# SSD norm sums in the state product's PSUM bank, and attention's reciprocal roots written to PSUM

## What was changed

The SSD norm's sums and roots move from bank 5 to columns 0 to 255 of bank 6. The scores of the next block are issued before the output of this one, the sum follows the wait for the addition of the state product, and VectorE scales after it has taken the block's output. The state product of a block waits for the scaling of the norm tile before. In attention, ScalarE's Exp writes the reciprocal roots over the sums in PSUM, and VectorE's product reads them there; the sum of squares waits until the product of two units before has been made.

```diff
@@ -800,10 +800,8 @@
         sq, _ = nsum[(l, i)]
         nt = s_norm_tiles(l)[i][1] * 128
         pe.wait_ge(*at("s_sq", l, i))
-        if i > 0:
-            pe.wait_ge(*at("s_fin", l, i - 1))
         for m in range(4):
-            mm = pe.matmul(ps[5][:, 256:256 + nt], lhsT=ones_b, rhs=sq[:, m, :], start=m == 0, stop=m == 3)
+            mm = pe.matmul(ps[6][:, 0:nt], lhsT=ones_b, rhs=sq[:, m, :], start=m == 0, stop=m == 3)
         mm.then_inc(*sig("s_sm", l, i))
 
     def s_order(l):
@@ -859,10 +857,12 @@
                 pe_s_L(pe, l, n + 1, 1, rev[n + 1])
                 if n > 0:
                     pe.wait_ge(*at("s_H", l, 1, n - 1))
+                if n - 4 in ends:
+                    pe.wait_ge(*at("s_fin", l, ends[n - 4]))
                 pe_s_dH(pe, l, 1, n, c, ps[6], 256, xwb)
             pe.wait_ge(*at("s_PT", l, n))
-            if n - 3 in ends:
-                pe_s_sum(pe, l, ends[n - 3])
+            if n + 1 < NB:
+                pe_s_S(pe, l, n + 1, rev[n + 1])
             pe.wait_ge(*at("s_Cw", l, n))
             if n > 0:
                 pe.wait_ge(*at("s_hc", l, n - 1))
@@ -870,13 +870,15 @@
                 pe.wait_ge(*at("s_u", l, n - 1))
             else:
                 pe.wait_ge(*at("s_hb", l, 0, NB - 2))
+            if n - 3 in ends:
+                if n + 1 < NB:
+                    pe.wait_ge(*at("s_H", l, 1, n))
+                pe_s_sum(pe, l, ends[n - 3])
             pe_s_y(pe, l, n, c)
-            if n + 1 < NB:
-                if n - 3 in ends:
-                    pe.wait_ge(*at("s_fin", l, ends[n - 3]))
-                pe_s_S(pe, l, n + 1, rev[n + 1])
         for n in (NB - 3, NB - 2, NB - 1):
             if n in ends:
+                if n - 2 in ends:
+                    pe.wait_ge(*at("s_fin", l, ends[n - 2]))
                 pe_s_sum(pe, l, ends[n])
 
     def keys_of(tb):
@@ -921,7 +923,7 @@
         n = TILES[a_units(l)[u][0]][1]
         pe.wait_ge(*at("a_sq", l, u))
         if u >= 2:
-            pe.wait_ge(*at("a_ln", l, u - 2))
+            pe.wait_ge(*at("a_fin", l, u - 2))
         pe.matmul(ps[4 + u % 2][:, 0:n], lhsT=bones[:], rhs=asq[u % 2][:, 0:n], start=True, stop=True).then_inc(*sig("a_ss", l, u))
 
     def pe_a_v(pe, l, ti):
@@ -1373,7 +1375,7 @@
         dve.wait_ge(*at("s_rs", l, i))
         for m in range(4):
             o_ = yT[:, 4 + m, b0 * 128:(b0 + nb) * 128]
-            fin = dve.scalar_tensor_tensor(out=o_, in0=ps[5][:, 256:256 + nb * 128], scalar=convp[:, 28 + m:29 + m], in1=o_, op0=ALU.mult, op1=ALU.mult)
+            fin = dve.scalar_tensor_tensor(out=o_, in0=ps[6][:, 0:nb * 128], scalar=convp[:, 28 + m:29 + m], in1=o_, op0=ALU.mult, op1=ALU.mult)
         fin.then_inc(*sig("s_fin", l, i))
 
     def dve_ssd(dve, l):
@@ -1419,9 +1421,9 @@
             if n + 1 < NB:
                 dve_s_H(dve, l, 1, n, ps[6], 256)
                 dve_s_Cw(dve, l, n + 1, rev[n + 1])
+            dve_s_u(dve, l, n, c)
             if n - 3 in ends:
                 dve_s_fin(dve, l, ends[n - 3])
-            dve_s_u(dve, l, n, c)
             if n + 1 < NB:
                 dve_s_PT(dve, l, n + 1)
         for n in (NB - 3, NB - 2, NB - 1):
@@ -1434,7 +1436,7 @@
         out = kTa[:, s0:s0 + n] if f == 0 else qTa[:, f - 1, s0:s0 + n]
         if ti > 0:
             dve.wait_ge(*at("a_t", l, u))
-        dve.tensor_tensor(out=out, in0=(at1[u % 2] if ti > 0 else aq[u % 3])[:, 0:n], in1=ars[u % 2][:, 0:n], op=ALU.mult)._wait_ge(*at("a_rs", l, u)).then_inc(*sig("a_fin", l, u))
+        dve.tensor_tensor(out=out, in0=(at1[u % 2] if ti > 0 else aq[u % 3])[:, 0:n], in1=ps[4 + u % 2][:, 0:n], op=ALU.mult)._wait_ge(*at("a_rs", l, u)).then_inc(*sig("a_fin", l, u))
 
     def dve_a_v(dve, l, ti):
         s0, n, _ = TILES[ti]
@@ -1768,8 +1770,8 @@
     def act_s_rs(act, l, i):
         nt = s_norm_tiles(l)[i][1] * 128
         rs = nsum[(l, i)][1]
-        act.activation(out=rs[:], in_=ps[5][:, 256:256 + nt], func=AF.Ln, bias=EPS, scale=1.0 / 512)._wait_ge(*at("s_sm", l, i)).then_inc(*sig("s_ln", l, i))
-        act.activation(out=ps[5][:, 256:256 + nt], in_=rs[:], func=AF.Exp, scale=-0.5)._wait_ge(*at("s_ln", l, i)).then_inc(*sig("s_rs", l, i))
+        act.activation(out=rs[:], in_=ps[6][:, 0:nt], func=AF.Ln, bias=EPS, scale=1.0 / 512)._wait_ge(*at("s_sm", l, i)).then_inc(*sig("s_ln", l, i))
+        act.activation(out=ps[6][:, 0:nt], in_=rs[:], func=AF.Exp, scale=-0.5)._wait_ge(*at("s_ln", l, i)).then_inc(*sig("s_rs", l, i))
 
     def act_ssd(act, l):
         rev, off, ends = s_order(l)
@@ -1810,9 +1812,9 @@
     def act_a_rs(act, l, u):
         n = TILES[a_units(l)[u][0]][1]
         if u >= 2:
-            act.wait_ge(*at("a_fin", l, u - 2))
+            act.wait_ge(*at("a_rs", l, u - 2))
         act.activation(out=ars[u % 2][:, 0:n], in_=ps[4 + u % 2][:, 0:n], func=AF.Ln, bias=64 * EPS, scale=1.0)._wait_ge(*at("a_ss", l, u)).then_inc(*sig("a_ln", l, u))
-        act.activation(out=ars[u % 2][:, 0:n], in_=ars[u % 2][:, 0:n], func=AF.Exp, scale=-0.5)._wait_ge(*at("a_ln", l, u)).then_inc(*sig("a_rs", l, u))
+        act.activation(out=ps[4 + u % 2][:, 0:n], in_=ars[u % 2][:, 0:n], func=AF.Exp, scale=-0.5)._wait_ge(*at("a_ln", l, u)).then_inc(*sig("a_rs", l, u))
 
     def act_a_dr(act, l, qi):
         act.activation(out=den[qi % 2][:], in_=den[qi % 2][:], func=AF.Ln)._wait_ge(*at("a_da", l, qi, 1)).then_inc(*sig("a_dl", l, qi))
```

## The program it belongs to

```python
def rms_norm(x, g):
    xf = x.astype(jnp.float32)
    y = xf * lax.rsqrt(jnp.mean(xf * xf, axis=-1, keepdims=True) + EPS)
    return (y * g.astype(jnp.float32)).astype(x.dtype)

# SSD, for each chunk of a direction
    h_new = jnp.exp(a_end)[..., None, None] * h + jnp.einsum('bhs,bhsp,bhsn->bhpn', w, xc, bc)
    scores = jnp.einsum('bhtn,bhsn->bhts', cc, bc) * seg * dtc[..., None, :]
    y = (jnp.einsum('bhts,bhsp->bhtp', scores, xc)
         + jnp.exp(acum)[..., None] * jnp.einsum('bhtn,bhpn->bhtp', cc, h))
# SSD, at the end: sum of both directions, skip, gate, norm over the width of 512
    y = (y + d_skip.astype(f32)[:, None] * xs).reshape(bsz, n, SSD_WIDTH)
    return rms_norm(y * jax.nn.silu(p['ssd_z'].astype(f32)), norm_g).astype(p['ssd_z'].dtype)

# attention: norm over the 64 of a head, then rope
    ql = axial_rope(rms_norm(pl['att_q'].reshape(bsz, n, ATT_Q_HEADS, dh), qn_g), rows, cols)
    kl = axial_rope(rms_norm(pl['att_k'].reshape(bsz, n, ATT_KV_HEADS, dh), kn_g), rows, cols)
```

## Baseline

| what | value |
|---|---|
| time, median of 3 runs | 3025.25 us |
| lowest, highest | 2826.53, 3125.41 us |
| profiled execution's own time | 2837.55 us |
| its span, slowest core (core 5) | 2836.0 us |
| spans of the eight cores | 2813.4 to 2836.0 us |
| granted TensorE clock, median of each die | 0.936, 0.932 |
| TensorE matmul busy | 2378.6 us (84%) |
| VectorE busy | 1621.7 us (57%) |
| ScalarE busy | 1265.8 us (45%) |
| GpSimd busy | 633.6 us (22%) |

### Its profile

The page is one execution under the profiler, slowest core; times in us unless marked ns, Lnnn a source line. Parts: engine busy times, 40 slices in busy tenths (PEclk is TensorE's granted clock), DMA queues, the critical chain, the costliest instruction groups (busy, mean ns, idle before and its releaser), DMA issues.

```text
span 2836.0 us, 42287 instructions; the slowest of 8 cores (2813.4 to 2836.0 us)
## 1 busy us (share of the span) xinstructions
PE 2378.6 (84%) x14602; PEld 1211.4 (43%) x14602; DVE 1621.7 (57%) x2784; ACT 1265.8 (45%) x2306; POOL 633.6 (22%) x606
## 2 busy tenths in 40 slices
PE   3788868777678999999995977687776799999998
PEld 3434655434124445554442445453331144444444
DVE  1344877656733566566655437776575445666665
ACT  3554765565683521111135547645557824111112
POOL 1022542555600000000000323425564000000000
PEclk7778989888899999999997989898888999999999
DMA  9440950003305435543402203200033051221202
GB/s 200 165 59 13 93 46 1 9 1 46 45 1 148 54 58 86 74 57 49 61 30 92 37 12 24 16 1 8 1 45 45 1 150 29 45 45 30 45 16 119
DMA packets 167099, 145.76 MB, mean 51 GB/s; under 512 B 59052, under 2 KB 145196, under 8 KB 166640
## 3 DMA queue, kind: packets, MB, share of 16 engines
q0 software_dynamic: 140976, 83.56, 23.5%
q1 hardware_dynamic: 25920, 59.49, 6.2%
HBM read 200.37 MB, written 26.21 MB: 80 GB/s over the span
## 4 chain that ended last, share of the span: by engine, by line
PE 59%; DVE 11%; issue 11%; ACT 9%; POOL 5%; DMA 3%; DVEq 0%; POOLq 0%; ACTq 0%; SPq 0%
PE ps L1018 16%; PE ps L1005 15%; PE ps L987 6%; PE ps L736 4%; PE ps L485 4%; ACT X_PTa L1841 2%; PE ps L956 2%; POOL X_at L1948 2%; DMA Y_wm<-w_mod 1%; DVE Ym_mPT L1290 1%; PE ps L420 1%; DVE W_ntmp L1134 1%; PE ps L630 1%; DVE X_mh L1304 1%; ACT H_hT L1588 1%
## 5 line engine op out<-in xcount | busy, mean ns | idle before, releaser
L1018 PE MATMUL ps<-Y_hid,Y_yT 128*128 128x512 bf16 (+1 forms) x2304 | 494.4, 371 | 20.9 <-DVE X_xT L1525 20.9
L1868 ACT ACTIVATE Y_rl<-ps 128x512 f32<-128x512 f32 (+1 forms) x288 | 164.2, 573 | 716.8 <-PE ps L1005 704.4
L1005 PE MATMUL ps<-H_hT,Y_yT 128*128 128x512 bf16 (+1 forms) x2304 | 481.7, 367 | 2.3 <-DVE X_xT L1484 2.3
L1525 DVE SCALAR_TENSOR_TENSOR X_xT<-ps,C_modp,X_xT 128x512 f32<-128x512 f32 (+1 forms) x576 | 405.4, 720 | 70.6 <-PE ps L1018 34.3
L1507 DVE TENSOR_TENSOR Y_hid<-Y_rl 128x512 bf16<-128x512 f32 (+1 forms) x288 | 189.8, 663 | 316.0 <-ACT Y_rl L1868 315.4
L1018 PEld LDWEIGHTS ps<-Y_hid,Y_yT 128*128 128x128 bf16 x2304 | 225.7, 99 | 266.0 <-issue 30.5
L1005 PEld LDWEIGHTS ps<-H_hT,Y_yT 128*128 128x128 bf16 x2304 | 225.3, 98 | 247.1 <-issue 3.2
L987 PE MATMUL ps<-Y_yT,W_wo 128*128 128x512 bf16 (+1 forms) x864 | 182.7, 375 | 9.9 <-DVEq L396 9.7
L1841 ACT ACTIVATE X_PTa<-ps 128x1024 bf16<-128x1024 f32 x160 | 156.7, 1018 | 44.7 <-PE ps L947 25.4
L485 PE MATMUL ps<-H_hT,W_mw 128*128 128x512 bf16 (+1 forms) x640 | 147.7, 397 | 34.2 <-DVE W_graw L1173 27.5
L2102 POOL DMA_DIRECT2D Y_yT<-w_up x16 | 14.2, 887 | 635.3 <-PE ps L987 329.5
(11 more groups left out here) (278 smaller groups left out, 4257.5 us busy)
## 6 DMA issues: line engine op xcount, KB each, us to landing
xs_scratch<-X_xT SPq DMA_DIRECT2D x8, 2048.0 KB, 7.9
X_xT<-xs_scratch SPq DMA_DIRECT2D x8, 2048.0 KB, 21.2
Y_yT<-w_up POOLq DMA_DIRECT2D x16, 1024.0 KB, 9.9
Y_yT<-w_down POOLq DMA_DIRECT2D x32, 512.0 KB, 7.2
W_wm<-w_mod POOLq DMA_DIRECT2D x12, 1024.0 KB, 9.4
Y_xin<-x SPq DMA_DIRECT2D x16, 512.0 KB, 8.9
W_mw<-w_in POOLq DMA_DIRECT2D x8, 1024.0 KB, 15.3
out<-W_xo SPq DMA_DIRECT2D x16, 512.0 KB, 2.8
```

The source lines that it names most:

```text
L1005: mm = pe.matmul(ps[fc][:, 0:n], lhsT=wu[sl % 2][:, k, fc * 128:(fc + 1) * 128], rhs=hT[:, k, s0:s0 + n], start=k == 0, stop=k == 7)
L1018: mm = pe.matmul(ps[4 + i % 3][:, 0:n], lhsT=wd[sl % 2][:, 4 * (c // 4) + fc, (c % 4) * 128:(c % 4 + 1) * 128], rhs=hid[s % 2][:, fc, 0:n] ...
L1525: dve.scalar_tensor_tensor(out=xT[:, c, s0:s0 + n], in0=ps[4 + i % 3][:, 0:n], scalar=modp[l][:, 40 + c, j:j + 1], in1=xT[:, c, s0:s0 + n] ...
L1868: act.activation(out=rl[fc % 2][:, 0:n], in_=ps[fc][:, 0:n], func=AF.Relu)._wait_ge(*at("f_up", l, s, fc)).then_inc(*sig("f_rl", l, s, fc))
```

## Timing with the edit

The edit saved 0.92% of the run time.

| | before | after |
|---|---|---|
| time, median | 2925.89 us | 2800.64 us |
| lowest, highest | 2825.68, 3125.41 us | 2797.53, 2801.96 us |
| spans of the eight cores, profiled execution | 2813.4 to 2836.0 us | 2782.9 to 2799.2 us |
| granted TensorE clock, median of each die | 0.936, 0.932 | 0.941, 0.942 |

That gives a ratio of 0.9908, 95% interval 0.9889 to 0.9928, about 26 us less. The kernel is faster, by less than half of the 58 us that were forecast.

A forecast was written before the change was run, and what follows sets the result against it. The prediction saw VectorE's norm scaling stalling SSD's last loop and VectorE, blocked with GpSimd, limiting attention's query units. SSD's 37 us and attention's 21 us made 58 off 2837, other stages unchanged: 2779 us, range 2738 to 2820.

The forecast's parts named there:

- the stall of the score product would go, worth 2.3 us a norm, 37 us in all: SSD's last loop: TensorE's 3.16 us wait for VectorE's norm scaling vanishes, saving 2.3 us for each of some 16 norms.
- ScalarE's square and half a microsecond of later sum: SSD's norm block: square still ahead of the next exponentials, sum waiting about 0.5 us for the state's addition; limits the saving.
- VectorE's scaling, now ahead of the next weighted scores, might delay the loop: SSD's loop, strongest way to slower: 1.9 us by 17, attention's product still slow, about 2869 us; slower by over 2%: 0.03.
- the norm product would fall from 1.65 to 0.7 us with one operand in PSUM: Attention's query units: VectorE's product, reading two f32 SBUF operands, drops from 1.65 to 0.7 us with one in PSUM.
- the period would fall from 3.37 to 2.7 us, 21 us in all: Attention's query units: time per unit falls to some 2.7 us, 0.66 us by 32 units, 21 us.
- the sum of VectorE's operations: Attention's query unit: shuffle, rope product and norm product, 3.37 us before, expected 2.4 us after.
- the added wait of the sum of squares would close no cycle: Attention: the sum's new wait for the product two units back closes no cycle as long as the 2.7 us period.
- The starting point: Whole kernel: the execution of 2837 us from which the forecast's 58 us were taken.

## Looking back

### Why the prediction found the right places and priced them too high

The forecast was 2779 us, 58 us less than 2837; measured were 2800.64 us, a ratio of 0.9908 (0.9889 to 0.9928), about 26 us less. The main cause of the measured gain is that TensorE's wait for VectorE's norm scaling in SSD's loop is gone: the SSD part alone, with attention put back, made the kernel 20 us faster (2807.55 us, ratio 0.9929). The main cause of the miss is that in both stages a second limit stood close behind the one that the change removed.

**SSD: the stall of the score product would go, worth 2.3 us a norm, 37 us in all.** The stall went: 41.0 us of waiting before, 0.0 after. The worth was mis-sized: the loops of both layers gave 21.6 us (267.5 to 245.9), 1.3 us for each of 17 norms, and two blocks with one norm gave 1.55 us (15.15 on core 5 before, 13.6 on core 0 after). The step that failed is the price of what remains. I had taken 0.86 us off the stall's 3.16, for ScalarE's square and half a microsecond of later sum, and overlooked where the roots stand in ScalarE's program. ScalarE works in order; it stands at the Ln until TensorE's norm sum is made, and the two exponentials behind it are what GpSimd's sum of decays for the next block waits for. That wait was in the kernel before already, 42.2 us in all, and is as long in the kernel after, 43.4. So of two blocks only one gained, 2.35 us from one sum of decays to the next, and the one with the roots lost 0.81, since the norm sum that the roots wait for now comes later. In that one GpSimd stood 3.65 us.

With the roots moved behind these two exponentials and nothing else altered, GpSimd stood 0.45 us, two blocks took 11.67 us, the loops 229.2 us, and the kernel 2780.12 us (ratio 0.9836), 20 us less than with the change alone. The loops are then 38 us shorter than before. That this equals the 37 us forecast for the change itself is chance, since the forecast had no term for the roots. The granted clock rose with it, and its share of the gain was not separated. Nor was the move tried in the kernel before, so how much of it the change of banks is needed for stays open.

**SSD: VectorE's scaling, now ahead of the next weighted scores, might delay the loop.** In the changed kernel it did not: it ended 0.05 us ahead of GpSimd's sum of decays, which the weighted scores need too (566.56 and 566.61, core 0). With the roots moved the scaling kept its place and the loop still shortened by 16.7 us, but there it is the last to end: the weighted scores started 0.96 us behind GpSimd's sum (563.51, 564.47), when the scaling was done.

**Attention: the norm product would fall from 1.65 to 0.7 us with one operand in PSUM.** Right: 0.68 us. Two operands in SBUF are not slow by themselves: in the kernel before, core 0, first layer, the product took 0.68 to 0.69 us in the three key units in which GpSimd stood when it began, and 1.76 in the one that began while GpSimd's product ran (668.95 against 668.41).

**Attention: the period would fall from 3.37 to 2.7 us, 21 us in all.** Wrong: it fell to 3.09, and the units' stage by 8.7 us (162.0 to 153.3), of which one execution can be off by some 2. The step that failed is the sum of VectorE's operations, in which the rope product stayed at 0.99 us. I had named the cause, that a VectorE product with two operands in SBUF and a GpSimd operation block each other, and then treated the blocked time as the norm product's own. It belongs to whichever such product meets GpSimd. The rope product also reads two operands in SBUF; freed from the norm product, it meets GpSimd's addition and rises to 1.54 us on average, 1.8 in the steady stretch, while GpSimd's own product stays at 1.72 there. With the shuffled operand of the rope product in PSUM as well, it took 0.69 us, GpSimd's product 1.27, the period was 2.64 us, and the kernel took 2786.02 us (ratio 0.9851), and the units 20 us less than before: the 21 that I had forecast for the change, which the change by itself does not reach.

The Trainium skill states in "SBUF — State Buffer", section "Who interferes with whom", that a VectorE instruction with two SBUF inputs contends with a GpSimd instruction that reads SBUF, and that one with at most one SBUF input, outside the two-port modes, does not. The trace agrees: 1.65 against 0.68 us for the norm product, 1.54 against 0.69 for the rope product. The same section says that the order of issue decides who blocks. The runs show that either may be the one held back: in the kernel before, a key unit's norm product that began at 675.55 (core 0) took 0.68 us and the addition that GpSimd began at 675.71 took 1.65 instead of 1.27; and in one unit of the kernel with four banks for the sums of squares the rope product takes 0.69 us and GpSimd's addition 1.82.

**Attention: the added wait of the sum of squares would close no cycle.** Right, though it looks costly in the profile (TensorE idle 28.0 us before it). With four banks instead of two for the sums the wait fell to 5.1 us, another for the square took its place (18.1 us), and the stage stayed (153.4 us against 153.3).

**The starting point.** I took the profiled execution's 2837 us; the lowest times of before are 2825.68 and 2826.53 us. That hid some 10 us of the miss: the time came out 22 us above the forecast of 2779, the gain 32 us below that of 58.

### What to carry to other kernels

When an engine works its program in order, the worth of removing a stall is bounded by the next wait in the same loop: look for the operation that stands idle at the head of another engine's program, and ask who waits for what is queued behind it. Here a move of two short ScalarE operations, on top of the change, was worth as much as SSD's part of the change, 20 us each. When two engines block each other over operands in SBUF, count every instruction of that kind in the loop, since taking one out can hand its blocked time to the next; here 22 of 31 us came back that way, and the larger part of the gain (11.5 of 20 us) came when the second was out too. A wait that grows by 28 us need not cost anything: here it took nothing from the stage.

### What the runs showed of the hardware

ScalarE's Exp of a 128x512 tile did not become slower by writing to PSUM. Timelines of core 5 before and of core 0 after:

```profile
715.48 0.63 ACT L1815 ACTIVATE X_ars<-X_ars 128x512 f32<-128x512 f32 x1
```

```profile
715.68 0.60 ACT L1817 ACTIVATE ps<-X_ars 128x512 f32<-128x512 f32 x1
```

VectorE's shuffle took 0.69 us into PSUM and 0.73 into SBUF. So in both places the bank costs the writer nothing.

The blocking lengthens the operations of both engines: GpSimd's product takes 1.27 us undisturbed and 1.72 behind a rope product that it meets, VectorE's rope product 0.69 and 1.80.

Behind a stall of 3.16 us in the kernel before, matmuls of 512 columns took 0.61 to 0.63 us, against 0.38 to 0.39 in the next block, where TensorE had not stood so long. The granted clock was 0.51 from 577.0 to 580.3 us, so nearly all of that stretch ran at the lower of the two levels (1.2 of 2.4 GHz), and 1.00 from 584 to 588 (core 5). The kernel after has such a stretch too, from 567.0 to 570.4 at 0.53 (core 0), behind a wait of 1.79 us for an exponential. The two stretches are about as long, so the clock does not account for the 1.55 us that the two blocks gave. Over SSD's first loop the mean granted clock was 0.87 after and 0.83 before (core 0), and how much of the whole loop's gain is the clock's was not separated.
